# Modulation weights as contraction slices of 2048 columns

### What is the reference?

```python
def adaln(c, w, b):
    m = jax.nn.silu(c) @ w + b            # c: 9 rows of 1024; w: 1024 x 6144, float32
    m = m.reshape(c.shape[0], 1, 6, D_MODEL)
    return [m[:, :, k] for k in range(6)]

def modulate(x, g, shift, scale):
    return rmsnorm(x, g) * (1 + scale) + shift
...
for i in range(DEPTH):                    # DEPTH = 2
    mp = adaln(c_prompt, w_ada[i], b_ada[i])
    ms = adaln(c_sample, w_ada[i], b_ada[i])
```

### Which lines change?

A tile now holds one contraction slice of 2048 columns. The four column groups hold the four column quarters of one block, and eight tiles are added up in PSUM. There are 6 blocks instead of 24. VectorE copies each block once, and its turn is four products with 36 moving columns each (columns of the identity) instead of four with 9 for each of four blocks. The tiles stand one in each head of the first loop, and one or two in each head of the second. The constant C_SEL goes.

```diff
-def ada1_pairs(h):
-    return range(h * 12 // H, (h + 1) * 12 // H)
+def ada1_tiles(h):
+    return range(h * 24 // H, (h + 1) * 24 // H)
...
         def ada(layer, base, first, last):
-            for j in range(2 * (last - first)):
+            for j in range(DC * (last - first)):
                 n = base + j
                 if n >= NS:
                     sp.wait_ge(s["units"], unit(n - NS))
-                col = 512 * (first + j // 2)
-                fill(n % NS, slot4(n), wada[layer, :, 4 * (j % 2):4 * (j % 2) + 4, col:col + 512])
+                col = 2048 * (first + j // DC)
+                fill(n % NS, ring[:, n % NS, :], wada[layer, :, j % DC, col:col + 2048])
...
-        def ada_partials(n, b_, free):
-            pe.wait_ge(s["ada_copied"], free)
-            for u in range(2):
-                tile_ready(n + u)
-                for k in range(4):
-                    rows = slice(32 * k, 32 * k + 32)
-                    m = mm(b_[rows, :], scT[:, 4 * u + k, :], slot4(n + u)[:, k, :], start=u == 0, stop=u == 1, skip_group_check=True)
-                    if k % 2:
-                        m.then_inc(s["units"], 1)
-        def ada_turn(u, out, copied):
-            pe.wait_ge(s["ada_copied"], copied)
-            for q in range(4):
-                m = mm(out[q], adaS[:, u, q * P:(q + 1) * P], cst[:, C_SEL:C_SEL + 9], start=True, stop=True)
-            m.then_inc(s["ada_turned"], 1)
+        def ada_tile(n, k, b_):
+            tile_ready(n)
+            for v_ in range(4):
+                m = mm(b_[32 * v_:32 * v_ + 32, :], scT[:, k, :], ring[:, n % NS, 512 * v_:512 * (v_ + 1)],
+                       start=k == 0, stop=k == DC - 1, skip_group_check=True)
+                if v_ % 2:
+                    m.then_inc(s["units"], 1)
+        own_rows = ident.rearrange("p (v j) -> p v j", v=4)[:, :, 0:9]
+        def ada_turn(blk, out):
+            pe.wait_ge(s["ada_copied"], blk + 3)
+            for q in range(4):
+                m = mm(out.rearrange("p (v q j) -> p v q j", v=4, q=4)[:, :, q, :], adaS[:, blk % 2, q * P:(q + 1) * P], own_rows,
+                       start=True, stop=True)
+            m.then_inc(s["ada_turned"], 1)
...
-            if h % 2 == 0:
-                if h:
-                    adar_turn(h // 2 - 1)
-                ada_partials(ADAR + h, bank[3], 4 + h // 2 + 2)
+            if h == DC:
+                pe.wait_ge(s["ada_copied"], 4)
+            ada_tile(ADAR + h, h % DC, bank[3])
+            if h == DC + 1:
+                ada_turn(1, bank[7][:, TP:TP + 144])
...
-            for p in ada1_pairs(h):
-                if p:
-                    ada1_turn(p - 1)
-                ada_partials(ADA1 + 2 * p, bank[3 + 4 * (p % 2)], 12 + p + 1)
+            for t in ada1_tiles(h):
+                if t == 2 * DC:
+                    pe.wait_ge(s["ada_copied"], 6)
+                ada_tile(ADA1 + t, t % DC, bank[(3, 7, 3)[t // DC]])
+                if t % DC == 1 and t > DC:
+                    ada1_turn(t // DC - 1)
             turn_p(h)
```

More of the change, by code:

```diff
@@ L144 @@
 C_TIE = C_SMASK + 16
-C_SEL = C_TIE + NE
-C_TOK = C_SEL + 9
+C_TOK = C_TIE + NE
 C_KEY = C_TOK + 3
@@ L438, in slot8 @@
         return ring[:, n % NS, :].rearrange("p (c n) -> p c n", c=8)
-    def slot4(n):
-        return ring[:, n % NS, :].rearrange("p (c n) -> p c n", c=4)
     def lat_of(b):
@@ L487, in _ @@
         sp.dma_start(xn[0:NB, 2, :], a["x_sample"].rearrange("b s d -> (b s) d")).then_inc(s["tokens_moved"], 16)
-        ada(0, ADA0, 0, 4)
+        ada(0, ADA0, 0, 1)
         for j, w in enumerate((256, 256, 160)):
             fill8(IN0 + j, w, win0[:, :, 256 * j:256 * j + w])
-        ada(0, ADAR, 4, 12)
-        ada(1, ADA1, 0, 12)
+        ada(0, ADAR, 1, 3)
+        ada(1, ADA1, 0, 3)
         for j in range(4):
@@ L499, in _ @@
         sp.wait_ge(s["units"], unit(GU + 3 - NS))
-        sp.wait_ge(s["ada_turned"], 24)
+        sp.wait_ge(s["ada_turned"], 6)
         for b in (4, 5):
@@ L591, in _ @@
                 g.wait_ge(s["units"], unit(GU + 3 - NS))
-                g.wait_ge(s["ada_turned"], 24)
+                g.wait_ge(s["ada_turned"], 6)
             if b == 0:
@@ L751, in _ @@
         pe.transpose(bank[5][:, 2 * P:2 * P + 21], vn[0:21, 2, :], ident[0:21, 0:21]).then_inc(s["start_turned"], 1)
-        def ada_partials(n, b_, free):
-            pe.wait_ge(s["ada_copied"], free)
-            for u in range(2):
-                tile_ready(n + u)
-                for k in range(4):
-                    rows = slice(32 * k, 32 * k + 32)
-                    m = mm(b_[rows, :], scT[:, 4 * u + k, :], slot4(n + u)[:, k, :], start=u == 0, stop=u == 1, skip_group_check=True)
-                    if k % 2:
-                        m.then_inc(s["units"], 1)
-        def ada_turn(u, out, copied):
-            pe.wait_ge(s["ada_copied"], copied)
+        def ada_tile(n, k, b_):
[8 more added lines that the diff above has]
+            pe.wait_ge(s["ada_copied"], blk + 3)
             for q in range(4):
-                m = mm(out[q], adaS[:, u, q * P:(q + 1) * P], cst[:, C_SEL:C_SEL + 9], start=True, stop=True)
+                m = mm(out.rearrange("p (v q j) -> p v q j", v=4, q=4)[:, :, q, :], adaS[:, blk % 2, q * P:(q + 1) * P], own_rows,
+                       start=True, stop=True)
             m.then_inc(s["ada_turned"], 1)
         pe.wait_ge(s["cond_silu"], 1)
[L773 to L784, removed]
+        for k in range(DC):
+            ada_tile(ADA0 + k, k, bank[4])
+            square_sum(0, k)
+        ada_turn(0, bank[6][:, 0:144])
         for m_ in range(6):
@@ L864, in _ @@
                 head_back(h - 1)
-            if h % 2 == 0:
-                if h:
-                    adar_turn(h // 2 - 1)
-                ada_partials(ADAR + h, bank[3], 4 + h // 2 + 2)
+            if h == DC:
[3 more added lines that the diff above has]
+                ada_turn(1, bank[7][:, TP:TP + 144])
         head_back(H - 1)
-        adar_turn(7)
+        ada_turn(2, bank[3][:, 0:144])
         def scores(h):
@@ L907, in _, with ada1_turn @@
         scores(0)
-        def ada1_turn(p):
-            ada_turn(p % 2, [bank[2][:, 36 * p + 9 * q:36 * p + 9 * q + 9] for q in range(4)], 12 + p + 3)
+        def ada1_turn(blk):
+            ada_turn(3 + blk, bank[2][:, 144 * blk:144 * (blk + 1)])
         for h in range(H):
@@ L921, in _ @@
                 values(h - 1)
-        ada1_turn(11)
+        ada1_turn(2)
         values(H - 1)
@@ L1804, in ada_add, with ada_rows @@
             v.wait_ge(s["ada_added"], nth)
-        for q in range(4):
-            v.wait_ge(s["units"], unit(ADA0 + 2 * q + 1))
-            v.tensor_copy(adaS[:, q % 2, :], bank[4 + q % 2][:]).then_inc(s["ada_copied"], 1)
+        def ada_rows(blk, last, b_):
+            v.wait_ge(s["units"], unit(last))
+            v.tensor_copy(adaS[:, blk % 2, :], b_[:]).then_inc(s["ada_copied"], 1)
+        ada_rows(0, ADA0 + DC - 1, bank[4])
         v.wait_ge(s["std_ready"], 1)
         link(v.reciprocal(rstd[:], rvar[:]))
-        v.wait_ge(s["ada_turned"], 4)
+        v.wait_ge(s["ada_turned"], 1)
         ada_add(0, bank[6][:, 0:144], 0, 16, 1)
@@ L1834, in _ @@
         for h in range(H):
+            if h % DC == DC - 1:
+                ada_rows(h // DC + 1, ADAR + h, bank[3])
             v.wait_ge(s["q_rotated"], h + 1)
@@ L1840, in _ @@
             v.tensor_copy(qpeT[0:ROPE, :, h], qT[64:96, h, TP:T]).then_inc(s["q_ready"], 1)
-            if h % 2 == 0:
-                v.wait_ge(s["units"], unit(ADAR + h + 1))
-                v.tensor_copy(adaS[:, (h // 2) % 2, :], bank[3][:]).then_inc(s["ada_copied"], 1)
         v.wait_ge(s["qlat_done"], H)
-        v.wait_ge(s["ada_turned"], 12)
-        ada_add(0, bank[7][:, TP:TP + 252], 16, 44, 2)
-        ada_add(0, bank[3][:, 0:36], 44, 48, 3)
+        v.wait_ge(s["ada_turned"], 3)
+        ada_add(0, bank[7][:, TP:TP + 144], 16, 32, 2)
+        ada_add(0, bank[3][:, 0:144], 32, 48, 3)
         v.wait_ge(s["zeroed"], 3)
@@ L1870, in _ @@
             normalise(h)
-            for p in ada1_pairs(h):
-                v.wait_ge(s["units"], unit(ADA1 + 2 * p + 1))
-                v.tensor_copy(adaS[:, p % 2, :], bank[3 + 4 * (p % 2)][:]).then_inc(s["ada_copied"], 1)
+            for t in ada1_tiles(h):
+                if t % DC == DC - 1:
+                    ada_rows(3 + t // DC, ADA1 + t, bank[(3, 7, 3)[t // DC]])
             if h >= 3 and h % 2:
@@ L1879, in _ @@
         v.tensor_copy(oT[:, H // 2 - 1, 0:TP], bank[(H // 2 - 1) % 2][:, 0:TP]).then_inc(s["o_copied"], 1)
-        v.wait_ge(s["ada_turned"], 24)
+        v.wait_ge(s["ada_turned"], 6)
         ada_add(1, bank[2][:, 0:432], 0, 48, 4)
@@ L2393, in constants @@
     c[:, C_TIE:C_TIE + NE] = NE - np.arange(NE)[None, :]
-    c[:, C_SEL:C_SEL + 9] = i[:, None] % 32 == np.arange(9)[None, :]
     c[:, C_KEY:C_KEY + NE] = c[:, C_TIE:C_TIE + NE] + np.where(np.arange(NE) == 0, 1e6, 0.0)
```

### What does the profiler show before the change?

One profiled execution on the slowest core, in us unless ns is written; L12 is line 12 of the kernel. 1 busy time (PEld: TensorE's weight loads), 2 busy tenths in 40 slices (PEclk: granted clock), 3 DMA queues, 4 the chain that ended last, 5 costly groups with the idle time before them and its releaser, 6 DMA issues.

```text
span 1714.8 us, 20876 instructions
## 1 busy us (share of the span) xinstructions
PE 1637.2 (95%) x8068; PEld 1037.3 (60%) x8068; DVE 428.6 (25%) x992; ACT 278.3 (16%) x621; POOL 115.6 (7%) x195
## 2 busy tenths in 40 slices
PE   6999998899999999998899999999999999999998
PEld 3554554478888878877787544554445454544444
DVE  2233332230000035679567200010000100010113
ACT  2122222220000022346513100000000000000001
POOL 0000404200000010020010200000000100010000
PEclk9999899999999999988899999999999999999999
DMA  9755884244433563544359899999999999999998
GB/s 356 262 185 203 274 293 118 86 141 148 147 117 120 165 224 114 160 137 153 89 197 368 305 334 388 386 381 389 380 397 382 381 377 392 386 376 395 391 384 318
DMA packets 255195, 462.96 MB, mean 270 GB/s; under 512 B 13454, under 2 KB 112811, under 8 KB 251989
## 3 DMA queue, kind: packets, MB, share of 16 engines
q1 hardware_dynamic: 240544, 413.94, 67.7%
q0 software_dynamic: 12048, 46.53, 8.2%
q10 hardware_dynamic: 2512, 1.23, 0.3%
HBM read 445.97 MB, written 15.88 MB: 269 GB/s over the span
## 4 chain that ended last, share of the span: by engine, by line
PE 86%; DVE 7%; DMA 2%; issue 2%; ACT 2%; SPq 1%; POOLq 0%; POOL 0%; DVEq 0%; ACTq 0%
PE bank L1365 18%; PE bank L1052 9%; PE bank L1406 9%; PE bank L1380 9%; PE bank L1022 8%; PE bank L1418 5%; PE bank L1066 5%; PE bank L761 3%; PE bank L1100 2%; PE bank L851 1%; PE bank L798 1%; DMA st<-in_state_ssm 1%; PE bank L769 1%; PE bank L1168 1%; PE bank L856 1%
## 5 line engine op out<-in xcount | busy, mean ns | idle before, releaser
L1365 PE MATMUL bank<-ring,hg 128*128 128x512 f32 (+1 forms) x624 | 251.8, 560 | 0.7 <-ACT hg L1697 0.7
L1365 PEld LDWEIGHTS bank<-ring,hg 128*128 128x128 f32 x624 | 118.0, 190 | 130.1 <-issue 127.7
L1052 PE MATMUL bank<-hT,ring 128*128 128x264 f32 x704 | 156.9, 386 | 0.3 <-ACT hT L1477 0.3
L1052 PEld LDWEIGHTS bank<-hT,ring 128*128 128x128 f32 x704 | 133.7, 190 | 23.4 <-issue 0.6
L2317 DVE TENSOR_TENSOR actH<-sgH,bank 128x512 f32<-128x512 f32 (+1 forms) x24 | 15.4, 643 | 455.4 <-PE bank L1365 455.4
L1022 PE MATMUL bank<-hT,ring 128*128 128x264 f32 x512 | 118.6, 393 | 1.6 <-ACT hT L1477 1.3
L1406 PE MATMUL bank<-ring,turnH 128*128 128x512 f32 x256 | 114.3, 599 | 3.3 <-ACT turnH L1722 3.3
L1022 PEld LDWEIGHTS bank<-hT,ring 128*128 128x128 f32 x512 | 99.0, 194 | 19.9 <-issue 2.1
L1380 PE MATMUL bank<-ringx,hg 128*64 128x256 f32 x832 | 93.0, 381 | 0.0
L1406 PEld LDWEIGHTS bank<-ring,turnH 128*128 128x128 f32 x256 | 47.2, 190 | 67.8 <-issue 66.9
L1066 PE MATMUL bank<-actT,ring 128*128 128x264 f32 x352 | 79.1, 386 | 0.6 <-DVE actT L1934 0.6
(11 more groups left out here) (528 smaller groups left out, 1833.4 us busy)
## 6 DMA issues: line engine op xcount, KB each, us to landing
ring<-in_moe_w_down SPq DMA_DIRECT2D x70, 1024.0 KB, 13.3
ring<-in_moe_w_up SPq DMA_DIRECT2D x59, 1024.0 KB, 11.8
ring<-in_moe_w_gate SPq DMA_DIRECT2D x55, 1024.0 KB, 12.1
ring<-in_w_ada SPq DMA_DIRECT2D x48, 1024.0 KB, 9.1
ringx<-in_moe_w_gate SPq DMA_DIRECT2D x37, 1024.0 KB, 11.6
ringx<-in_moe_w_up SPq DMA_DIRECT2D x33, 1024.0 KB, 12.8
ring<-in_ssm_w_in SPq DMA_DIRECT2D x20, 1024.0 KB, 5.3
ringx<-in_moe_w_down SPq DMA_DIRECT2D x20, 1024.0 KB, 12.7
```

The costliest lines, as they stand in the source:

```text
L1052: m = mm(bank[2 * w + q][:, 0:T], slot8(tl)[:, k, q * P:(q + 1) * P], hT[:, k, :], start=k == 0, stop=k == DC - 1)
L1365: m = mm(bank[b_][:, 0:width], hg[:, k, 0:CAPH], w[:, kk, :], start=k == 0, stop=k == DC - 1)
```

### How fast was the old version?

| | before |
|---|---|
| median of 3 runs | 1716.27 us (1710.91 to 1716.49) |
| span of the profiled execution | 1714.8 us |
| TensorE busy | 1637.2 us (95%) |
| VectorE busy | 428.6 us (25%) |
| ScalarE busy | 278.3 us (16%) |
| mean DMA rate | 270 GB/s |
| chain that ended last, TensorE's share | 86% |

### What did the forecast say?

TensorE was taken as the bound: 5.9 us (first loop) + 9 (second loop) + 0.5 (opening) - 1.5 (single tiles, wider turns) = 14 us saved. That gave 1702 us, between 1694 and 1711.

### Faster or slower?

Change in run time: -1.2%.

The changed kernel takes 1695.03 us (median of 4 runs, 1690.09 to 1698.84) against 1714.72 us (1710.91 to 1716.49). The ratio is 0.9877, with a 95% interval of 0.9847 to 0.9907: 1.2% faster. In a second set of runs it took 1691.77 us against 1716.27 us, ratio 0.9854 (0.9827 to 0.9882). The forecast was 1702 us, 1694 to 1711 us.

A forecast was written before the change was run, and what follows sets the result against it.

The forecast's parts named there:

- TensorE sets the pace in both loops: Layer 0's head loop (80 to 160 us) and layer 1's (181 to 259 us): TensorE bounds, except softmax waits without a pair.
- First loop: 6 turns of 0.99 us, 5.9 us: Layer 0's head loop, 80 to 160 us: 6 of 8 turns go, all on TensorE's chain, saving 5.9 us.
- Second loop: 9 us: Layer 1's part of the loop, 181 to 259 us: 9 of 12 turns go and tiles spread, 79 us becoming 70 us.
- The opening: 0.5 us: Opening, limited by eight weight tiles until 32.0 us: the limit stays, and 0.5 us is saved.
- Single tiles and 36 columns: 1 to 2 us back: Single tiles between heads and turns of 36 columns for 9 may cost 1 to 2 us back.
- Tiles one or two in each head fill the softmax wait: Layer 1's loop: one tile (0.93 us) fills part of the 1.55 us softmax wait in eight heads.
- The transfers could cap it: 200 to 240 us, DMA full at 366 to 373 GB/s: tiles ask about 366 GB/s; eight loaded ahead should just hold.
- a row of 8 KB could land slower: Weight loads a third slower: opening loses some 9 us, last 16 tiles some 22, ending about 1733 us; slower overall: 0.04.
- Everything behind starts earlier by the same amount: Work behind the two loops: starts earlier by the amount saved, since TensorE stays the bound.

### Why was the prediction right in direction and short in size?

**The main cause.** The change is faster because 18 of 24 turns (products that bring the modulation onto the partitions, moving 9 columns each) are gone, 15 of them from TensorE's chain in the two loops. They cost their own time, and in the first loop they also brought TensorE's clock to half for three stretches. With 15 idle turns put back into the changed kernel, and nothing else, it took 1704.83 us, ratio 0.9936 (0.9917 to 0.9955) to the kernel before, against 0.9854 (0.9827 to 0.9882) without them: 13 us of the 24 us gain gone. The first loop, from first query to first score, took 93.2 us with them, 93.1 us in the kernel before, and 82.4 us without. Wide products of nearly the same duration, put before the query instead of before the tile, gave 87.8 us and no half clock. In the profiles the two loops are 23.7 us shorter by the change, and the idle turns bring back 16.1 us of it: all of the first loop's gain, but 5.4 of 13.0 us in the second. Tiles put back in pairs bring back another 2.9 us there; the last 4.7 us no run brought back.

**Point by point.**

- *TensorE sets the pace in both loops, and the removed turns lie on its chain.* Right for the pace. With the turns put back both loops grew, by 10.8 and 5.4 us, but in the second loop the turns are less than half of the gain.
- *First loop: 6 turns of 0.99 us, 5.9 us.* The work was sized right and the result was 10.7 us, since the sum took the clock as unchanged. This is the step that failed: the term for the granted clock was missing. In the kernel before, tiles behind turns took 3.48, 2.93 and 3.16 us in place of 1.85 us; with two queries slowed as well that is 4.9 us. Turns and clock make 10.8 us; single tiles took 1.1 us back, and the end of the loop was 0.9 us shorter. The clock could be read beforehand: the profile of the kernel before has a mean clock of 0.96 over 80 to 160 us.
- *Second loop: 9 us, 7.2 us of it nine turns of 0.80 us and the rest tiles that fill waits.* It gave 13.0 us, though nine idle turns put back cost only 5.4 us, as part of each is hidden in a wait. The kernel before stood at half clock from 171 to 185 us and again near 240 us, the changed one only until 166 us. The mean clock of 2 us windows, each short of 1.00 counted as lost time, gives 8.1 us lost before and 3.0 us after, an estimate from above, as TensorE waited in part of these stretches; without them 79.4 and 71.5 us, where the prediction had 79 and 70 us. By this estimate the totals of the work come out within 1.5 us, and some 5 us of clock were again not in the sum. The turns alone do not explain them: the half clock at the start of the second loop lasts 13.7 us before the change and 6.8 us after it, 6.8 us with the turns put back and 10.2 us with the tiles in pairs. Its cause stays open.
- *The opening: 0.5 us.* It gave 1.3 us. The prediction kept the limit of eight tiles landing by 32.0 us; with rows of 8 KB they land sooner, and with rows cut to 2 KB again the wait until 32.05 us came back.
- *Single tiles and 36 columns: 1 to 2 us back.* Right: a single tile is 1.00 us, half a pair 0.93 us; a turn 1.01 instead of 0.99 us. In the first loop that is 1.1 us for the tiles.
- *Tiles one or two in each head fill the softmax wait.* Right in kind: with tiles back in pairs the second loop took 2.9 us more, the first none.
- *The transfers could cap it, or a row of 8 KB could land slower.* Neither came. The rate rose from 366 to 394 GB/s, and cutting it back to 375 GB/s cost nothing in the loops.
- *Everything behind starts earlier by the same amount.* Right up to the router (25.0 us ahead at 259 us, 24.4 us at 933 us). From there to the end the first two profiles lose some 7 us of the lead: a half-clock stretch lasted some 24 us in the changed kernel and some 3 us in the other. In a second profile of the kernel before it lasted 24 us, with the same 14.70 us for the same 48 records. It comes with executions of both kernels; two profiles of the kernel before, one with each length, span 1714.8 and 1722.8 us.

**What stays open.** No run separated the 18 copies that left VectorE. One of them stood in the chain of the kernel before (0.69 us from 168.45 us, between two heads' rotations just ahead of the second loop), and TensorE waited 0.60 us for it. From the last head's products to the first score the kernel before took 3.2 us and the changed kernel 2.4 us. With the copies gone but the tiles back in pairs it was 3.2 us again, with a wait of 0.61 us for the one copy left, so the place of the last tile can account for this. Nor was it shown why three turns of eight are followed by half clock and the others not, or whether it is the width of the products or their place ahead of a tile that matters.

**Busy, and still at half clock.** With the idle turns put back, TensorE was busy 14.00 of 14 us from 90 to 104 us, at a mean clock of 0.88. The Trainium skill, "TensorE: Matmul & The Clock Gate", What's actually happening, says that a gate sets the clock to 1.2 or 2.4 GHz by how busy TensorE was of late. The trace agrees on the two levels (windows of 1 us inside the stretches read 0.50, outside them 1.00); but "busy" as the profile counts it did not keep the clock up, with narrow products ahead of the tiles.

### What carries over to other kernels?

Price a removed small product twice: its own time on the chain, and what the work behind it takes where the profile shows half clock there. Read the granted clock over the stretch before summing durations; a mean of 0.96 over 80 us was 3 us that no row of the removed work shows. Adding partial sums in PSUM over more steps, so that they are turned once, beat adding them by narrow products afterwards here, where a bank could be held that long.

### What was not expected of the hardware?

- TensorE fell to half clock with no idle time in the profile (2.00 of 2 us busy in the window before, and in the one in which it fell): three stretches of some 3 to 4 us in a loop with eight turns of 9 columns, behind the same turns in two profiles, and none in four profiles with two turns, nor with six wide products added in another place.
- Once low at the router, the clock stayed at 0.50 for some 24 us, in which 24 float32 products of 128 columns (48 records) ran in 14.70 us instead of 8.29 us, in four of eight profiles across both kernels and their variants.
- From 200 to 220 us, with the 16 DMA engines full, transfers ran at 389 to 401 GB/s where the 1 MiB loads went in rows of 8 KB (four profiles), and at 364 to 375 GB/s in rows of 2 KB (three profiles).
